# Feed-forward products of two weight units as seven block products of sums in place of eight

**Profile.** How to read it: one execution, slowest core, us unless ns; L and a number is a source line. 1 busy time by engine, 2 the same in 40 slices (tenths; PEclk the granted TensorE clock), 3 DMA queues, 4 the chain that set the end, 5 groups by cost and what they waited for, 6 DMA issues and landing times.

```text
span 2669.9 us, 51802 instructions
## 1 busy us (share of the span) xinstructions
PE 2552.2 (96%) x21408; PEld 2421.9 (91%) x21408; DVE 1167.0 (44%) x1907; ACT 1211.1 (45%) x1746; POOL 736.5 (28%) x563
## 2 busy tenths in 40 slices
PE   7989999999999999999999799999999998999997
PEld 6967899998999999999989579899999998999997
DVE  3443677776411631021253536777774126310213
ACT  3252676776533252132242526767765324422322
POOL 4312111111111354333353031111111124433331
PEclk9989999999999999999999899999999999999999
DMA  4234577766777223222222255676777762322221
GB/s 142 80 123 172 143 190 186 194 173 182 177 173 160 82 72 87 88 88 89 82 89 80 107 215 131 180 197 177 190 192 173 161 148 64 95 87 87 87 88 66
DMA packets 87521, 353.43 MB, mean 132 GB/s; under 512 B 10800, under 2 KB 10864, under 8 KB 80928
## 3 DMA queue, kind: packets, MB, share of 16 engines
q0 software_dynamic: 36064, 167.93, 25.7%
q1 hardware_dynamic: 51264, 182.74, 21.9%
HBM read 321.55 MB, written 29.07 MB: 131 GB/s over the span
## 4 chain that ended last, share of the span: by engine, by line
PE 77%; DVE 8%; ACT 5%; DMA 4%; issue 4%; DVEq 1%; ACTq 1%; POOL 1%; SPq 0%; POOLq 0%
PE acc L443 21%; PE acc L444 21%; PE acc L446 21%; DVE region L1503 2%; DMA out_stout<-region 2%; PE px L775 1%; DVE region L1615 1%; DVE region L1621 1%; PE acc L873 1%; PE acc L490 1%; DMA wring_parts<-in_wst 1%; PE px L787 1%; PE px L715 1%; PE px L637 1%; PE px L675 1%
## 5 line engine op out<-in xcount | busy, mean ns | idle before, releaser
L443 PE MATMUL acc<-xhi,whi 128*128 128x272 f32 x3552 | 988.8, 296 | 13.0 <-DMA wring_parts<-in_wst 9.4
L444 PE MATMUL acc<-xlo,whi 128*128 128x272 f32 x3552 | 959.9, 289 | 0.0
L446 PE MATMUL acc<-xhi,wring_parts 128*128 128x272 f32 x3552 | 737.4, 289 | 0.0
L924 ACT ACTIVATE whi<-wring 128x1024 fp32r<-128x1024 f32 x340 | 358.9, 1056 | 782.2 <-DMA wring<-in_wst 741.4
L443 PEld LDWEIGHTS acc<-xhi,whi 128*128 128x128 f32 x3552 | 670.3, 189 | 36.8 <-issue 32.4
L1762 POOL TENSOR_TENSOR wring_parts<-wring,whi 128x1024 fp32r<-128x1024 f32 x198 | 478.8, 2420 | 717.0 <-ACT whi L924 703.8
L444 PEld LDWEIGHTS acc<-xlo,whi 128*128 128x128 f32 x3552 | 670.1, 189 | 2.6
L446 PEld LDWEIGHTS acc<-xhi,wring_parts 128*128 128x128 f32 x3552 | 556.8, 188 | 0.0
L443 PE MATMUL acc<-region_parts,whi 128*128 128x272 f32 x1792 | 483.2, 289 | 0.0
L444 PE MATMUL acc<-big_parts,whi 128*128 128x272 f32 x1536 | 413.0, 288 | 0.0
L446 PE MATMUL acc<-region_parts,wring_parts 128*128 128x272 f32 x1792 | 370.7, 288 | 0.0
(11 more groups left out here) (236 smaller groups left out, 2782.5 us busy)
## 6 DMA issues: line engine op xcount, KB each, us to landing
wring<-in_wst SPq DMA_DIRECT2D x340, 512.0 KB, 3.6
wring_parts<-in_wst POOLq DMA_DIRECT2D x142, 512.0 KB, 6.6
region<-scratch_ac POOLq DMA_DIRECT2D x16, 1088.0 KB, 8.5
region<-in_st POOLq DMA_DIRECT2D x16, 1024.0 KB, 6.9
out_stout<-region POOLq DMA_DIRECT2D x16, 1024.0 KB, 7.6
big<-in_kc POOLq DMA_DIRECT2D x16, 768.0 KB, 6.5
big<-in_vc POOLq DMA_DIRECT2D x16, 768.0 KB, 8.1
out_kv<-region POOLq DMA_DIRECT2D x2, 3264.0 KB, 9.8
```

The source lines that it names most:

```text
L443: nc.tensor.matmul(o, w_hi_, hi, start=first, stop=False)
L444: nc.tensor.matmul(o, w_hi_, lo, start=False, stop=False)
L446: mm = nc.tensor.matmul(out[:, 512 * h:512 * h + HT], w_lo_, parts(h)[0], start=False, stop=last)
L924: hi = nc.scalar.activation(whi[:, slot, :], whole[:, slot, :], ACT.Copy)
```

**Old kernel.**

| what | value |
|---|---|
| time, median of 3 runs (lowest, highest) | 2663.45 us (2657.43, 2666.04) |
| span of the profiled execution | 2669.9 us |
| PE busy in the span | 2552.2 us (96%) |
| DVE busy | 1167.0 us (44%) |
| ACT busy | 1211.1 us (45%) |
| POOL busy | 736.5 us (28%) |
| HBM rate over the span | 131 GB/s |

**Computes.**

```python
x = layer_norm(DEEPNORM_ALPHA * x + mix, ln1_g, ln1_b)
hid = jnp.square(jax.nn.relu(jnp.einsum('bld,df->blf', x, w_up)))
x = layer_norm(DEEPNORM_ALPHA * x + jnp.einsum('blf,fd->bld', hid, w_down), ln2_g, ln2_b)
```

**Patch.** Two units (a pair of up tiles, or two halves of a down product) are cut into a two by two grid of blocks, and their product with a two by two grid of activations is formed by seven block products of sums (31 such groups a layer; the first pair of units stays as it was). One block product is 4 x 3 matmuls of 272 columns, so a group is 84 matmuls where two units were 96. DVE forms three summed weight blocks and overwrites one more (`sums`, four adds of 512 columns). ACT rounds seven blocks of 512 columns, and POOL makes the seven low parts (`quad_low`). The summed activation blocks are made once a layer for x and once for every group of hidden tiles (`turn_one` to `turn_three`, `turns_high`, `turns_low`). The products leave PSUM in pieces through DVE and ACT. "up" groups make hidden tiles, "first" and "down" groups add to the output; DVE does the turns of a hidden group in the slot of the group behind it. The core of the diff:

```diff
-U_QKV, U_GRP, U_MRG, U_WO, U_FFN, UNITS = 0, 18, 66, 98, 106, 170
+U_QKV, U_GRP, U_MRG, U_WO, U_FFN, UNITS = 0, 18, 66, 98, 106, 108
+QUADS = 31
...
+def quad_of(n):
+
+    if n < 3:
+        return ("up" if n else "head"), n + 1, None
+    q, i = divmod(n - 3, 8)
+    if i < 4:
+        return ("down" if i else "first"), q, i
+    return "up", 4 * q + i, None
...
+ORDER = {"head": (1, 3, 2, 5, 7, 6, 4), "up": (1, 6, 5, 4, 2, 7, 3), "down": (1, 6, 5, 4, 2, 7, 3),
+         "first": (1, 2, 3, 4, 5, 6, 7)}
+BLOCK = {1: 0, 2: 1, 3: 6, 4: 3, 5: 2, 6: 4, 7: 5}
+OPERAND = {1: ("r", 0), 2: ("r", 2), 3: ("r", 1), 4: ("t", 3), 5: ("t", 0), 6: ("t", 2), 7: ("t", 1)}
...
+LOW_ORDER = {"first": ((0, 2), (6, 7), (2, 4), (4, 6))}
+LOW_OTHER = ((0, 2), (2, 4), (4, 5), (5, 7))
...
+            def product(n, p, out, rhs, kks=range(4), start=True):
+
+                for kk in kks:
+                    w_h, w_l = block_of(n, p, kk)
+                    hi, lo = rhs(p, kk)
+                    nc.tensor.matmul(out, w_h, hi, start=start and kk == 0, stop=False,
+                                     skip_group_check=not start)
+                    nc.tensor.matmul(out, w_h, lo, start=False, stop=False, skip_group_check=not start)
+                    mm = nc.tensor.matmul(out, w_l, hi, start=False, stop=kk == 3, skip_group_check=not start)
+                return mm
...
+            def quad(L, n, rhs, step=None):
+
+                for i, p in enumerate(ORDER["up"]):
+                    need_block(L, n, p)
+                    if p == 1:
+                        out = bank["Z"]
+                        bank_taken(L, n - 1, "Z")
...
+            def first_quad(L, n, q):
+
+                outs = {1: spare[0], 2: spare[1], 3: spare[2], 4: bank["Z"], 5: bank["X"], 6: bank["W"], 7: bank["Y"]}
+                pe.wait_ge(hid_split, 32 * L + 2 * (4 * q + 2) + 2)
+                for p in (1, 2, 3):
+                    need_block(L, n, p)
+                    product(n, p, outs[p], h_operand, range(3))
+                for p, name in ((4, "Z"), (5, "X")):
+                    need_block(L, n, p)
+                    bank_taken(L, n - 1, name)
+                    product(n, p, outs[p], h_operand, range(3))
+                pe.wait_ge(hid_split, 32 * L + 2 * (4 * q + 3) + 1)
+                for p in (1, 2, 3):
+                    product(n, p, outs[p], h_operand, (3,)).then_inc(q_done, 1)
+                pe.wait_ge(hid_split, 32 * L + 2 * (4 * q + 3) + 2)
+                for p in (4, 5):
+                    product(n, p, outs[p], h_operand, (3,)).then_inc(q_done, 1)
+                for p, name in ((6, "W"), (7, "Y")):
+                    need_block(L, n, p)
+                    bank_taken(L, n - 1, name)
+                    product(n, p, outs[p], h_operand).then_inc(q_done, 1)
...
+                for n in range(QUADS):
+                    kind, q, _ = quad_of(n)
+                    if kind == "head":
+                        head_quad(L)
+                    elif kind == "first":
+                        first_quad(L, n, q)
+                    elif kind == "up":
+                        quad(L, n, x_operand)
+                    else:
+                        quad(L, n, h_operand, rough_steps if n == QUADS - 2 else None)
...
+            def quad_high(L, n, lo, hi):
+
+                g = QUADS * L + n
+                if n >= 2:
+                    act.wait_ge(q_done, 7 * (g - 1))
+                use = L * len(range(n % 2, QUADS, 2)) + n // 2
+                if lo == 0:
+                    act.wait_ge(q_loaded[n % 2], 32 * use + 32)
+                    act.wait_ge(q_loaded12[n % 2], 16 * use + 16)
+                elif lo == 2:
+                    act.wait_ge(q_summed, 2 * g + 1)
+                else:
+                    act.wait_ge(q_summed, 2 * g + 2)
+                nc.scalar.activation(q_hi[n % 2][:, lo:hi, :], q_raw[n % 2][:, lo:hi, :], ACT.Copy).then_inc(q_high, 1)
...
+            def hidden_square(L, j):
+
+                i = j % 4
+                act.wait_ge(hid_raw, 15 * L + j)
+                nc.scalar.activation(h_raw[i][:, 1:3, :], h_raw[i][:, 1:3, :], ACT.Relu, scale=-1.0)
+                act.drain()
+                nc.scalar.activation(h_raw[i], h_raw[i], ACT.Square).then_inc(hid_sq, 1)
+                act.drain()
+                nc.scalar.activation(h_hi[i], h_raw[i], ACT.Copy).then_inc(hid_hi, 1)
+
+            def turns_high(L, j):
+                act.wait_ge(hid_turned, 16 * L + j + 1)
+                nc.scalar.activation(t_hi[j % 4], t_raw[j % 4], ACT.Copy).then_inc(hid_thi, 1)
...
+            def quad_slot(L, n):
+
+                kind, j, _ = quad_of(n)
+                after_up = n > 0 and KINDS[n - 1] in ("up", "head")
+                prev = n if n < 3 else 4 * ((n - 3) // 8) + (n - 3) % 8 - 1 if kind == "up" else 4 * j + 3
+                if n == 0:
+                    first_pair(L)
+                if after_up:
+                    hidden_square(L, prev)
+                if n == QUADS - 1:
+                    square_of(2 * L + 1, 0)
+                    square_of(2 * L + 1, 1)
+                if kind != "first":
+                    first_product(L, n)
+                if n + 1 < QUADS:
+                    quad_high(L, n + 1, 0, 2)
+                    quad_high(L, n + 1, 2, 4)
+                if kind == "up":
+                    fifth_product(L, n)
+                if after_up:
+                    turns_high(L, prev)
+                if n == 0:
+                    turns_high(L, 0)
+                if n + 1 < QUADS:
+                    quad_high(L, n + 1, 4, 7)
+                if kind in ("up", "head"):
+                    plain_corner(L, n, j)
...
+            def sums_one(L, n):
+
+                raw_ = q_raw[n % 2]
+                use = L * len(range(n % 2, QUADS, 2)) + n // 2
+                dve.wait_ge(q_loaded[n % 2], 32 * use + 32)
+                if n == 1:
+                    for k in range(2):
+                        unit_done(unit(L, U_FFN + k))
+                nc.vector.tensor_tensor(raw_[:, 5, :], raw_[:, 0, :], raw_[:, 2, :], ALU.add)
+                nc.vector.tensor_tensor(raw_[:, 2, :], raw_[:, 2, :], raw_[:, 3, :], ALU.add)
+                dve.drain().then_inc(q_summed, 1)
+
+            def sums_two(L, n):
+                raw_ = q_raw[n % 2]
+                nc.vector.tensor_tensor(raw_[:, 4, :], raw_[:, 0, :], raw_[:, 2, :], ALU.add)
+
+            def sums_three(L, n):
+                raw_ = q_raw[n % 2]
+                use = L * len(range(n % 2, QUADS, 2)) + n // 2
+                dve.drain()
+                dve.wait_ge(q_loaded12[n % 2], 16 * use + 16)
+                nc.vector.tensor_tensor(raw_[:, 6, :], raw_[:, 1, :], raw_[:, 4, :], ALU.add).then_inc(q_summed, 1)
+
+            def sums(L, n):
+                sums_one(L, n)
+                sums_two(L, n)
+                sums_three(L, n)
...
+            def corner12(L, n):
+
+                if n == 0:
+                    dve.wait_ge(q_done, product_done(L, 0, 5))
+                    nc.vector.tensor_tensor(b12, u2, bank["Y"], ALU.add).then_inc(q_dve, 1)
+                    dve.drain()
+                    dve.wait_ge(q_done, product_done(L, 0, 3))
+                    nc.vector.tensor_tensor(b12, b12, spare[1], ALU.add).then_inc(q_dve, 1)
+                else:
+                    dve.wait_ge(q_done, product_done(L, n, 3))
+                    nc.vector.tensor_tensor(b12, u2, bank["Y"], ALU.add).then_inc(q_dve, 1)
+
+            def square12():
+                dve.drain()
+                nc.vector.scalar_tensor_tensor(b12, b12, 0.0, b12, ALU.max, ALU.mult)
+                dve.drain()
+
+            def turn_one(L, j):
+                i = j % 4
+                dve.wait_ge(hid_sq, 16 * L + j + 1)
+                nc.vector.tensor_tensor(t_raw[i][:, 0:2, :], h_raw[i][:, 0:2, :],
+                                        b12.unsqueeze(1).to_broadcast([P, 2, HT]), ALU.subtract)
+
+            def turn_two(L, j):
+                i = j % 4
+                dve.drain()
+                nc.vector.scalar_tensor_tensor(t_raw[i][:, 2, :], t_raw[i][:, 0, :], -1.0, h_raw[i][:, 1, :],
+                                               ALU.mult, ALU.subtract)
+
+            def turn_three(L, j):
+                i = j % 4
+                dve.drain()
+                nc.vector.scalar_tensor_tensor(t_raw[i][:, 3, :], t_raw[i][:, 2, :], -1.0, h_raw[i][:, 2, :],
+                                               ALU.mult, ALU.subtract).then_inc(hid_turned, 1)
+
+            def hidden_low(L, j):
+                i = j % 4
+                dve.drain()
+                dve.wait_ge(hid_hi, 16 * L + j + 1)
+                nc.vector.tensor_tensor(h_lo[i], h_raw[i], h_hi[i].bitcast(F32), ALU.subtract).then_inc(hid_split, 1)
+
+            def turns_low(L, j):
+                i = j % 4
+                dve.wait_ge(hid_thi, 16 * L + j + 1)
```

(280 more changed lines are left out.)

249 lines of the change are left out of this document (206 added, 43 removed).

**Outcome.** The kernel now needs 6.0% more time.

The changed kernel takes 2822.74 us (median of 4 runs, 2814.89 to 2826.2) against 2664.15 us for the kernel before (4 runs, 2657.43 to 2666.04): a ratio of 1.0595, 95% interval 1.0573 to 1.0617, so 5.95% slower. The profiled execution's span is 2813.1 us.

A forecast was written before the change was run, and what follows sets the result against it. DVE's two-SBUF operations and POOL's work, excluding each other, were taken to bound feed-forward groups: 395 to 437 us a layer against 367, adding 56 to 140 over two layers to 2664.15. Forecast 2760 us, 8 in 10 within 2680 to 2840.

The forecast's parts named there:

- the main mechanism: Feed-forward groups: DVE's operations with two SBUF operands and POOL's work exclude each other, so their times add while TensorE waits.
- heavy groups: 16 feed-forward groups a layer that carry turns: POOL's 8.4 us plus DVE's 5.7 to 7.4, so 14.1 to 15.8 us.
- the forecast's own sum: A layer's 31 feed-forward groups take 395 to 437 us against 367 before; two layers add 56 to 140 us.
- TensorE would give back 92 us if nothing else stood in the way: Feed-forward: 84 matmuls replace 96, 10.37 us against 11.85 for two units; over 62 groups TensorE alone gives back 92 us.
- A DVE operation with two SBUF operands waits for POOL entirely, one that reads PSUM does not: Beside a POOL subtract before the change, a two-SBUF DVE operation took 2.04 us for 0.73; one reading PSUM 0.72.
- Light groups: The other 15 feed-forward groups a layer, without turns: DVE's 2.5 to 3.9 us added to POOL's, so 11 to 12.3 us.
- The groups that open a down product: "First" feed-forward groups, counted among the 16 a layer that carry turns, at 14.1 to 15.8 us each.
- ACT hides: In a feed-forward group with turns, ACT's about 8 us, at 1060 ns for 1024 columns, stays hidden.
- The way to the other side: Feed-forward engines mostly run side by side, TensorE bounds except in "first" groups: about 2610 us; faster by over 0.3% given 0.14.

**Why the prediction was right.**

The forecast was slower, 2760 us within 2680 to 2840; the kernel took 2822.74, 158.6 us more than before where 96 were forecast. The direction and the main mechanism, that the two engines exclude each other, were right; the account of the heavy groups was not. The increase lies above the 56 to 140 us that the forecast's own sum gave, and inside the range only because that was drawn wider. (The 56 is also a slip: 16 groups of 14.1 us and 15 of 11 make 391 us a layer and not 395, so the sum starts at about 47.)

The main cause of the slowdown is that DVE's operations with two SBUF operands and POOL's subtracts exclude each other, while the seven products need both engines for most of a slot (the time of one group). Two changes, one on either engine, each removed the loss: with a PSUM bank as second operand of these DVE operations and POOL's subtracts whole the kernel took 2612.16 us, and with DVE's operations untouched and POOL's subtracts cut to 8 of 512 columns 2606.11 us, against 2664 before the change.

- **TensorE would give back 92 us if nothing else stood in the way (right for a group, too large for the whole).** Two units were taken at 11.85 us and a group at 10.37. With the exclusion taken away, most groups took 10.5 to 10.57 us, so 62 groups give 80 us (62 x 1.3). The kernel gained 52 to 59 us in those runs; the groups that open a down product took about 11.2 us (21.8 us for such a group and the 10.57 us one ahead of it), and the rest at the ends of the stage was not taken apart.
- **A DVE operation with two SBUF operands waits for POOL entirely, one that reads PSUM does not (right).** It was read from one operation of 2.04 us in place of 0.73. In the changed kernel the operation that forms the first turns (the summed blocks of a hidden group) had a median of 2.79 us, and 0.72 with POOL's work cut; operations with a PSUM operand kept 0.43 us.
- **Heavy groups, an up product in whose slot DVE also makes turns, 14.1 to 15.8 us (right in size, partly by luck: the account was wrong).** They took 15.8. The forecast added POOL's 8.4 us to DVE's exclusive 5.7 to 7.4, as if the pair never stood idle. In a heavy slot POOL stands still for 3.3 and again 3.4 us, and it is DVE that is never free: its operations, 9.3 us by their lengths with POOL's work cut, take 15.3 us, since the square, two steps of the turns and one add are held up for 6 us. The four weight sums are not held up there, because POOL waits for them; freeing them alone left heavy slots at 14.7 and 15.8 us by turns, and the kernel at 2792.29 us. With the square, the turns, the low parts and the adds freed and the sums left, it took 2675.42 us. So the chain of turns costs most (147 us), and the sums by themselves 30; the two freed together give 211. That is more than their sum, since the groups that open a down product need both: they fell from 18.8 us to 17.6 with the sums freed, to 17.2 with the rest freed, and to 11.2 with all.
- **Light groups, without turns, 11 to 12.3 us (right).** Most took 11.8: POOL's four subtracts, 8.96 us, and 2.8 us in which POOL waits for the next sums, of which the first is held up until POOL is done.
- **The groups that open a down product were counted as heavy ones (the mis-sized term).** Such a group and the heavy one ahead of it took 33.9 to 35.7 us together in the eight places; less 15.8 for the heavy slot this leaves 18.1 to 19.9. (DVE's own time in such a heavy slot, in the one read, is 13.8 us, so how the two share the time is a matter of reading, their sum is not.) That is about 4 us over the 15 in the middle of the forecast, in 8 groups some 31 of the 62 us by which it was short. There TensorE waits up to 10.3 us for the low parts of the newest hidden group, behind weight sums and turns that POOL holds up; with the exclusion gone this wait is 1.4 us at most. Another 18 us come from heavy groups at the upper end of their range (22 x 0.8), the rest from the ends of the stage and light groups.
- **ACT hides (right).** TensorE's 25.8 us of waits for ACT in the first layer came from ACT waiting in turn for DVE's turns, and in both runs without the exclusion it is not among TensorE's waits of 1.2 us and more.
- **The way to the other side, 2610 us, if the two engines ran side by side (did not happen, but the size was right).** Both runs without the exclusion came within 4 us of it.

The granted clock of 0.88 in the stage follows from TensorE's waits: it is 0.99 in both runs without the exclusion. In the heavy slot that was read TensorE is not on the chain that ended last, so the clock cost nothing there. In a group that opens a down product it adds to the loss: behind the wait of 10.29 us 24 matmuls took 5.7 us where some 3.0 are estimated from their spacing at the higher level. So about 2.7 of the 4 us by which such a group was mis-sized are the lower clock in the one that was read, and in both runs without the exclusion no matmul of the same group ran that slowly. What the slower clock cost in all was not isolated.

**What to carry to other kernels.**

Before trading matmuls for sums, count for each slot not only every engine's busy time but which DVE operations read two SBUF operands while POOL reads SBUF, and follow the chain of dependent ones: each link can wait for a whole POOL operation, so many short steps against a few long POOL operations should be a bad mix (argued from the slots here, other mixes were not run). With one operand read from PSUM, or with little work on POOL, DVE ran freely here. Both runs that show it left the right values out, so neither is a kernel to use: where the operand or the work can really be moved is still to be found. An operation for whose result POOL stands waiting is not held up, so find the held ones in the trace before moving anything.

**What the runs showed of the hardware.**

- The hold lasts until the POOL operation ends, whatever the DVE operation's own length: 272 columns took 2.46 us behind a subtract of 1024 columns, in place of 0.44.
- Where DVE has a queue of such operations, they and POOL's pieces can take turns: the first turns and the second step each waited for one subtract, and the third, fourth and fifth passed without (0.44, 1.01 and 1.29 us) while POOL waited for ACT.
- POOL is held as well, less: its subtract of 1024 columns took 2605 to 2638 ns in the changed kernel and 2422 with DVE reading PSUM.
- TensorE's granted clock fell after idling: 4.47 us of waiting ended at 1194.68 us in the changed kernel, and its matmuls, 0.12 us apart at first, were 0.23 us apart from 1195.53 to about 1198.7 us, the lower of the two levels (1.2 in place of 2.4 GHz).
